# The short low-weight products of each up-projection block are issued before the long high-weight ones

## The chip, the cores and the metric

The kernel runs on one core of one Trainium2 chip. The metric is the device time of one execution, in microseconds (us). A core has a matrix engine (PE, with its weight loads shown as PEld), a vector engine (DVE), a scalar engine (ACT), a general engine (POOL), and queues that issue transfers from memory (SP and others). Each engine runs its own instructions in order; they wait for one another through semaphores.

## The reference

Two decoder layers on a sequence of 256 positions, model width 1024, all in float32. Each layer adds a half-step gated feed-forward network, then an attention mix, then a second gated feed-forward network (FFN). The part that matters here is the FFN, of hidden width 2816:

```python
def swiglu(t, w_gate, w_up, w_down):
    return (jax.nn.silu(t @ w_gate) * (t @ w_up)) @ w_down
...
x = x + 0.5 * swiglu(rmsnorm(x, ffn1_norm[l]), ffn1_w_gate[l], ffn1_w_up[l], ffn1_w_down[l])
...
x = x + 0.5 * swiglu(rmsnorm(x, ffn2_norm[l]), ffn2_w_gate[l], ffn2_w_up[l], ffn2_w_down[l])
```

So there are four FFNs in one execution.

## The kernel before

Every product is made of three, so that float32 accuracy is kept with a reduced-precision operand type (fp32r). Weights arrive in float32 in a ring of four buffers (`raw`, 128x1024 elements each); ACT rounds each of them to a high part (`whi`, L555), and DVE subtracts to get the low part (`wlo`, L905). The same is done for activations (`act_hi`, `act_lo`, which stand side by side in `acts`; `ht_hi`, `ht_lo` for the hidden layer). The product is high x high, plus high activations x low weights, plus low activations x high weights. The transfer of the next raw buffer waits until DVE has split the last one (`split_done`), and a slot for the parts is reused once PE has counted it as freed (`unit_freed`).

The hidden width is cut into 11 groups of 256 columns. Group 0 is computed with rows of positions as output (`up_rows`, 512 columns per matmul: gate and up side by side), one half of the positions (t = 0, 1) after the other; ACT applies silu (`silu_block`, L610), DVE multiplies by the up part (`gate_times_up`, L977), and PE transposes the product (`transpose_h`, L1371, two 128x128 transposes), after which ACT and DVE split the transposed product (L614, L982).

Groups 1 to 10 are computed already turned: the weights are the stationary operand and the activations of all 256 positions move. That is `columns`, which the change touches. One call makes one block: a 128-row piece of the gate (j = 0) or of the up product (j = 1) for piece c of group g, in one bank of the accumulation memory PE writes into. It is eight matmuls of 512 columns (the high weights against `acts`, whose columns 0 to 255 are the high and 256 to 511 the low activations), and eight of 256 columns (the low weights against `act_hi`, added to columns 0 to 255). There are 4 blocks in each of 10 groups in each of 4 FFNs: 160 blocks. When a block is done, ACT copies its columns 256 to 511 (L618, L626), DVE adds columns 0 to 255 to them (L987, L991), and the silu, the product and its split follow. `down` multiplies a hidden piece by the down weights: for one t six matmuls of 512 columns (three in `product`, L1316, L1319 and L1320, for each half of the output), so twelve for a piece.

The order is written out by hand. In each FFN, `ffn` on PE ends group 0 for t = 1 (`up_rows`), and then calls the first block of group 1, `columns(l, f, 1, 0, 0, ..., amid=lambda: transpose_h(l, f, 1))`. `amid` is a piece of other work that is issued between the two runs of eight matmuls: here the two transposes of group 0's hidden product for t = 1. Their weight loads wait for `h_ready`, which `gate_times_up` raises on DVE. On DVE the order there is: two weight splits (`split(at + 3, 0)`, `split(at + 3, 1)`), then `gate_times_up(l, f, 1)`, then a further split, then `ht_low(l, f, 1)`. The block itself waits at its start for the first of the two splits (`half_split`, L1312). The other 156 blocks have no such piece between their two runs. Groups 2 to 9 run in a loop of two groups a turn, with addresses and counts kept in registers.

Of the kernel before, what the change touches and what calls it, by code (L numbers as in the profile page):

```python
# [24 lines left out]
P = 128  # L25
D = 1024
SEQ = 256
# [86 lines left out]
def hybrid_trunk(nc, x_in, stream, norm_gains, norm_cols, small_gains, col_gains, rope, out):  # L114
    with ExitStack() as ctx:
        def sb(name, shape, dt=F32):
            return ctx.enter_context(nc.sbuf_tensor(name, shape, dt))

        def pb(name, shape):
            return ctx.enter_context(nc.psum_tensor(name, shape, F32))  # L120

        def sem(name):
            return ctx.enter_context(nc.semaphore(name))
# [9 lines left out]
        acts = sb("acts", [P, 2 * TB, KD, P], F32R)  # L133
        act_hi, act_lo = acts[:, 0:TB], acts[:, TB:2 * TB]
# [51 lines left out]
        UV = [pb(f"UV{t}", [P, 2, 512]) for t in range(TB)]  # L186
# [6 lines left out]
        unit_freed = sem("unit_freed")  # L193
# [142 lines left out]
        def whi_half(unit, half):  # L336
            return whi[:, SLOT[unit], half * HC:(half + 1) * HC]

        def wlo_half(unit, half):
            return wlo[:, SLOT[unit], half * HC:(half + 1) * HC]  # L340
# [968 lines left out]
        def _(pe):  # L1309
            def half_split(unit, half, i=0):  # L1310

                pe.wait_ge(split_done, i * 6 + (RAW + half_no(unit, half) + 1))  # L1312
# [61 lines left out]
            def columns(l, f, g, c, j, i=0, freed=0, amid=None):  # L1374

                unit = l * LU + FFN_AT[f] + 3 * g + c
                half_split(unit, j, i)
                for k in range(KD):
                    last = pe.matmul(UV[c][:, j, :], whi_half(unit, j)[:, k * P:(k + 1) * P], acts[:, :, k, :],  # L1379
                                     start=k == 0, stop=False, skip_group_check=True)  # L1380
                    if k == 0 and freed:
                        last.then_inc(unit_freed, freed)
                if amid:
                    amid()
                for k in range(KD):
                    last = pe.matmul(UV[c][:, j, 0:SEQ], wlo_half(unit, j)[:, k * P:(k + 1) * P], act_hi[:, :, k, :],  # L1386
                                     start=False, stop=k == KD - 1, skip_group_check=True)
                last.then_inc(block_done, 1)

# [18 lines left out]
            def ffn_step(l, f, g, i=0):  # L1408

                columns(l, f, g, 0, 0, i)  # L1410
                columns(l, f, g, 0, 1, i)
                down(l, f, g - 1, 1, 0, i, freed=1)
                down(l, f, g - 1, 1, 1, i)
                columns(l, f, g, 1, 0, i, freed=1)
                columns(l, f, g, 1, 1, i)
                down(l, f, g, 0, 0, i, freed=1)
                down(l, f, g, 0, 1, i)
# [395 lines left out]
```

## Time and profile before

| | |
|---|---|
| time, median of 3 runs | 937.29 us (937.19 to 937.37) |
| profiled execution, span from first to last instruction | 935.2 us |
| granted PE clock in the 40 slices | 9 or more tenths in each |
| PE busy | 922.3 us (99%), 4970 matmuls |
| PEld busy | 784.0 us (84%) |
| DVE busy | 624.9 us (67%) |
| ACT busy | 533.6 us (57%) |
| transfers | 165.43 MB, mean 177 GB/s |

The profiled execution has no separate device time of its own on the page: its span stands for it, 2.09 us below the median of the timed runs, which also hold what lies before the first and after the last instruction. A matmul's busy time in these views (0.39 us for 512 columns) overlaps the next one's, so how fast PE really goes is read from the distance between starts. A row that merges several instructions ("x8") gives the start of the first and the busy time from there to the end of the last; the distance to the start of the next row is the time that the run of matmuls took.

### The profile page before, as it was taken

To read this page: it belongs to the slowest core of one execution; us is meant where nothing else is said; L and a number is where in the kernel's file an instruction comes from. 1 tells how busy PE (TensorE), PEld (TensorE's weight loads), DVE (VectorE), ACT (ScalarE), POOL (GpSimd) and SP (SyncE) were. 2 spreads that over 40 slices of the span, in tenths; PEclk is the share of its full clock that TensorE was granted. 3 is DMA by queue.
4 is the path that set the end of the run, shared out by engine and by line. 5 is a ranking of instruction groups with operands and counts; after the bars stand their busy time and mean duration, and the time that the engine had idled before them with its cause. 6 is when DMAs were issued, how large, how long until landed. Compare 5 with 4: busy or idle time off the path is not lost.

```text
span 935.2 us, 14752 instructions
## 1 busy us (share of the span) xinstructions
PE 922.3 (99%) x4970; PEld 784.0 (84%) x4970; DVE 624.9 (67%) x937; ACT 533.6 (57%) x1034; POOL 74.6 (8%) x159
## 2 busy tenths in 40 slices
PE   7999999999999999999999999999999999999998
PEld 5888888888788888888888888888887888888887
DVE  5766666685887666666676666666858776666663
ACT  7655554566875555554555555555669565555551
POOL 3000000023320000000020000000342100000000
PEclk9999999999999999999999999999999999999999
DMA  7855555551064755555556555555501566555541
GB/s 290 267 184 191 191 185 196 179 184 65 23 223 156 250 183 190 192 189 193 180 160 239 197 183 189 193 189 175 199 1 65 199 207 207 194 185 193 188 157 46
DMA packets 45814, 165.43 MB, mean 177 GB/s; under 512 B 5296, under 2 KB 5296, under 8 KB 45776
## 3 DMA queue, kind: packets, MB, share of 16 engines
q1 hardware_dynamic: 44496, 160.98, 50.2%
q0 software_dynamic: 992, 3.42, 1.2%
q8 instruction: 23, 0.38, 0.2%
q10 hardware_dynamic: 288, 0.54, 0.1%
q14 instruction: 15, 0.12, 0.0%
HBM read 163.86 MB, written 1.05 MB: 176 GB/s over the span
## 4 chain that ended last, share of the span: by engine, by line
PE 92%; DVE 3%; ACT 2%; issue 1%; DMA 1%; DVEq 1%; POOL 0%; SPq 0%; POOLq 0%
PE UV L1379 31%; PE UV L1386 16%; PE A L1316 12%; PE A L1319 11%; PE A L1320 11%; PE UV L1316 2%; PE UV L1320 2%; PE UV L1319 2%; PE UV L1641 1%; PE UV L1331 1%; ACT work L791 1%; DMA raw<-stream 1%; DVE wlo L905 1%; PE UV L1622 1%; PE A L1608 0%
## 5 line engine op out<-in xcount | busy, mean ns | idle before, releaser
L905 DVE TENSOR_TENSOR wlo<-raw,whi 128x1024 fp32r<-128x1024 f32 x304 | 370.5, 1224 | 127.8 <-ACT whi L555 127.3
L555 ACT ACTIVATE whi<-raw 128x1024 fp32r<-128x1024 f32 x304 | 317.0, 1051 | 11.2 <-DMA raw<-stream 11.0
L1379 PE MATMUL UV<-acts,whi 128*128 128x512 f32 x1280 | 318.8, 391 | 0.0
L1379 PEld LDWEIGHTS UV<-acts,whi 128*128 128x128 f32 x1280 | 234.9, 188 | 46.8 <-DVE wlo L905 1.5
L1386 PEld LDWEIGHTS UV<-acts,wlo 128*128 128x128 f32 x1280 | 174.3, 190 | 12.1
L1386 PE MATMUL UV<-acts,wlo 128*128 128x256 f32 x1280 | 178.8, 283 | 0.0
L1316 PE MATMUL A<-whi,ht_hi 128*128 128x512 f32 x352 | 138.2, 392 | 0.0
L1319 PE MATMUL A<-wlo,ht_hi 128*128 128x512 f32 x352 | 137.9, 392 | 0.0
L1320 PE MATMUL A<-whi,ht_lo 128*128 128x512 f32 x352 | 137.0, 389 | 0.0
L630 ACT ACTIVATE ht_hi<-work 128x256 fp32r<-128x256 f32 x80 | 33.4, 418 | 121.9 <-DVE work L996 121.9
L626 ACT ACTIVATE work<-UV 128x256 f32<-128x256 f32 x80 | 30.7, 384 | 88.8 <-PE UV L1386 88.6
L618 ACT ACTIVATE work<-UV 128x256 f32<-128x256 f32 x80 | 30.7, 383 | 87.4 <-PE UV L1386 87.4
L1320 PEld LDWEIGHTS A<-whi,ht_lo 128*128 128x128 f32 x352 | 66.1, 188 | 14.4
L1316 PEld LDWEIGHTS A<-whi,ht_hi 128*128 128x128 f32 x352 | 66.4, 189 | 11.6
L1319 PEld LDWEIGHTS A<-wlo,ht_hi 128*128 128x128 f32 x352 | 66.4, 189 | 10.7
L991 DVE TENSOR_TENSOR work<-UV,work 128x256 f32<-128x256 f32 x80 | 34.0, 425 | 50.5 <-ACT work L626 50.5
L1001 DVE TENSOR_TENSOR ht_lo<-work,ht_hi 128x256 fp32r<-128x256 f32 x80 | 34.0, 425 | 38.7 <-ACT ht_hi L630 38.7
L1316 PE MATMUL A<-whi,acts 128*128 128x512 f32 x136 | 55.2, 406 | 0.0
L459 POOL TENSOR_TENSOR sums<-sums,consts 128x1 f32<-128x1 f32 x12 | 8.7, 722 | 579.5 <-ACT qkn L577 390.6
L1320 PE MATMUL A<-whi,acts 128*128 128x512 f32 x136 | 53.2, 392 | 0.0
L1319 PE MATMUL A<-wlo,acts 128*128 128x512 f32 x136 | 53.1, 390 | 0.0
L987 DVE TENSOR_TENSOR work<-UV,work 128x256 f32<-128x256 f32 x80 | 33.9, 424 | 24.3 <-ACT work L618 24.3
(217 smaller groups left out, 849.6 us busy)
## 6 DMA issues: line engine op xcount, KB each, us to landing
raw<-stream SPq DMA_DIRECT2D x304, 512.0 KB, 3.3
gain<-norm_gains POOLq DMA_DIRECT2D x5, 512.0 KB, 5.7
out<-x SPq DMA_DIRECT2D x4, 256.0 KB, 2.1
sgain<-small_gains POOLq DMA_DIRECT2D x2, 324.0 KB, 4.1
x<-x_in SPq DMA_DIRECT2D x1, 512.0 KB, 3.6
x<-x_in ACTq DMA_DIRECT2D x1, 512.0 KB, 7.5
cs<-rope POOLq DMA_DIRECT2D x1, 128.0 KB, 5.4
cgain<-col_gains POOLq DMA_DIRECT2D x2, 1.0 KB, 4.2
```

Of the source, the lines that this page charges most:

```text
L555: act.activation(whi_half(unit, half), raw[:, n % RAW, :], ACT.Copy).then_inc(hi_done, 1)
L618: act.activation(gate_b, UV[c][:, 0, SEQ:512], ACT.Copy).then_inc(gate_copied, 1)
L630: act.activation(wide_h(g, c)[0], heads(h_w, TB), ACT.Copy).then_inc(h_w_hi_done, 1)
L905: dve.tensor_tensor(wlo_half(unit, half), raw[:, n % RAW, :], whi_half(unit, half).bitcast(F32), ALU.subtract).then_inc(split_done, 1)
L987: dve.tensor_tensor(gate_s, UV[c][:, 0, 0:SEQ], gate_b, ALU.add).then_inc(gate_summed, 1)
L991: dve.tensor_tensor(up_s, UV[c][:, 1, 0:SEQ], up_b, ALU.add).then_inc(up_summed, 1)
L1001: dve.tensor_tensor(lo, heads(h_w, TB), hi.bitcast(F32), ALU.subtract).then_inc(h_w_split, 1)
L1316: first = pe.matmul(dst, hi, w_hi, start=start, stop=False, skip_group_check=True)
L1319: pe.matmul(dst, hi, w_lo, start=False, stop=False, skip_group_check=True)
L1320: return pe.matmul(dst, lo, w_hi, start=False, stop=stop, skip_group_check=True)
L1379: last = pe.matmul(UV[c][:, j, :], whi_half(unit, j)[:, k * P:(k + 1) * P], acts[:, :, k, :], start=k == 0, stop=False, skip_group_check=True)
L1386: last = pe.matmul(UV[c][:, j, 0:SEQ], wlo_half(unit, j)[:, k * P:(k + 1) * P], act_hi[:, :, k, :], start=False, stop=k == KD - 1, skip_gr ...
```

## The change

In `columns` the two runs of eight matmuls change places. The low-weight matmuls of 256 columns now come first and open the accumulation (`start`), and carry the count for a freed slot; then comes `amid`, where there is one; then the high-weight matmuls of 512 columns, the last of which closes the block and raises `block_done`. Nothing else is changed, on any engine.

```diff
@@ -1376,14 +1376,14 @@
                 unit = l * LU + FFN_AT[f] + 3 * g + c
                 half_split(unit, j, i)
                 for k in range(KD):
-                    last = pe.matmul(UV[c][:, j, :], whi_half(unit, j)[:, k * P:(k + 1) * P], acts[:, :, k, :],
-                                     start=k == 0, stop=False, skip_group_check=True)
+                    low = pe.matmul(UV[c][:, j, 0:SEQ], wlo_half(unit, j)[:, k * P:(k + 1) * P], act_hi[:, :, k, :],
+                                    start=k == 0, stop=False, skip_group_check=True)
                     if k == 0 and freed:
-                        last.then_inc(unit_freed, freed)
+                        low.then_inc(unit_freed, freed)
                 if amid:
                     amid()
                 for k in range(KD):
-                    last = pe.matmul(UV[c][:, j, 0:SEQ], wlo_half(unit, j)[:, k * P:(k + 1) * P], act_hi[:, :, k, :],
+                    last = pe.matmul(UV[c][:, j, :], whi_half(unit, j)[:, k * P:(k + 1) * P], acts[:, :, k, :],
                                      start=False, stop=k == KD - 1, skip_group_check=True)
                 last.then_inc(block_done, 1)
```

After the change line L1379 is the run of 256 columns and line L1386 the run of 512.

The first place is PE's row at the first block of group 1 in the first FFN, where group 0 ends (UV), the two transposes of the hidden product (`ident`, `work`) stand inside the block, and `down` (A) follows. Before:

```order
L1320 MATMUL UV<-whi,acts 128x512
L1379 MATMUL UV<-acts,whi 128x512 x8
L1371 MATMUL UV<-ident,work 128x128 x2
L1386 MATMUL UV<-acts,wlo 128x256 x8
L1316 MATMUL A<-whi,ht_hi 128x512
```

and PE's row at the same place now:

```order
L1320 MATMUL UV<-whi,acts 128x512
L1379 MATMUL UV<-acts,wlo 128x256 x8
L1371 MATMUL UV<-ident,work 128x128 x2
L1386 MATMUL UV<-acts,whi 128x512 x8
L1316 MATMUL A<-whi,ht_hi 128x512
```

The transposes stand at the same index of the row, but eight matmuls of 256 columns, and not of 512, are ahead of them.

The second place is PE's row in the loop over groups 2 to 9, at the gate and up blocks of one piece, between two calls of `down`; REGISTER_ALU keeps the counts. Before:

```order
L1320 MATMUL A<-whi,ht_lo 128x512
L1312 REGISTER_ALU
L1379 MATMUL UV<-acts,whi 128x512 x8
L1386 MATMUL UV<-acts,wlo 128x256 x8
L1312 REGISTER_ALU
L1379 MATMUL UV<-acts,whi 128x512 x8
L1386 MATMUL UV<-acts,wlo 128x256 x8
L1396 REGISTER_ALU
L1312 REGISTER_ALU
L1316 MATMUL A<-whi,ht_hi 128x512
```

and PE's row in the loop now:

```order
L1320 MATMUL A<-whi,ht_lo 128x512
L1312 REGISTER_ALU
L1379 MATMUL UV<-acts,wlo 128x256 x8
L1386 MATMUL UV<-acts,whi 128x512 x8
L1312 REGISTER_ALU
L1379 MATMUL UV<-acts,wlo 128x256 x8
L1386 MATMUL UV<-acts,whi 128x512 x8
L1396 REGISTER_ALU
L1312 REGISTER_ALU
L1316 MATMUL A<-whi,ht_hi 128x512
```

Here the runs only swap within their block; the register work stands at the same block limits. The rows of DVE, ACT, POOL and SP are the same before and after.

## Rows read from the trace of the kernel before

**Rows 1.** The page: busy time of the engines; chain that ended last, by engine.
```profile
PE 922.3 (99%) x4970; PEld 784.0 (84%) x4970; DVE 624.9 (67%) x937; ACT 533.6 (57%) x1034; POOL 74.6 (8%) x159
...
PE 92%; DVE 3%; ACT 2%; issue 1%; DMA 1%; DVEq 1%; POOL 0%; SPq 0%; POOLq 0%
```

**Rows 2.** Busy time by stretch: loop of the second FFN, and its start.
```profile
core 0: us, PE busy (x) PEld busy (x) DVE busy (x) ACT busy (x) POOL busy (x), PEclk, DMA share, GB/s
304.00:472.00 168.00, 168.00 (x888) 144.71 (x887) 108.53 (x146) 87.56 (x145) 2.03 (x5) 1.00 0.57 195
...
292.00:304.00 12.00, 11.81 (x60) 9.35 (x58) 8.49 (x11) 9.51 (x13) 0.00 (x0) 1.00 0.47 163
```

**Rows 3.** Timeline of PE in the loop: start us, us, engine, line, operation.
```profile
402.24 1.98 PE L1379 MATMUL UV<-acts,whi 128*128 128x512 f32 x8
404.06 1.11 PE L1386 MATMUL UV<-acts,wlo 128*128 128x256 f32 x8
405.01 2.00 PE L1379 MATMUL UV<-acts,whi 128*128 128x512 f32 x8
406.85 1.11 PE L1386 MATMUL UV<-acts,wlo 128*128 128x256 f32 x8
407.80 0.40 PE L1316 MATMUL A<-whi,ht_hi 128*128 128x512 f32 x1
...
410.55 0.62 PE L1379 MATMUL UV<-acts,whi 128*128 128x512 f32 x2
```

**Rows 4.** Timeline of all engines, first block of group 1, second FFN.
```profile
298.21 2.36 DVE L905 TENSOR_TENSOR wlo<-raw,whi 128x1024 fp32r<-128x1024 f32 x2 [0.52 <-ACT whi L555]
...
299.49 1.69 PEld L1379 LDWEIGHTS UV<-acts,whi 128*128 128x128 f32 x8 [0.34 <-DVE wlo L905]
299.49 2.11 PE L1379 MATMUL UV<-acts,whi 128*128 128x512 f32 x8
...
299.62 0.39 ACT L610 ACTIVATE work<-UV 128x256 f32<-128x256 f32 x1 [0.49 <-PE UV L1320]
...
300.49 0.41 DVE L977 TENSOR_TENSOR work<-work,UV 128x256 f32<-128x256 f32 x1
...
301.21 0.37 PEld L1371 LDWEIGHTS UV<-ident,work 128*128 128x128 f32 x2
301.44 0.38 PE L1371 MATMUL UV<-ident,work 128*128 128x128 f32 x2
...
301.57 1.20 PE L1386 MATMUL UV<-acts,wlo 128*128 128x256 f32 x8
...
302.27 0.43 DVE L982 TENSOR_TENSOR ht_lo<-UV,ht_hi 128x256 fp32r<-128x256 f32 x1
...
302.61 0.40 PE L1316 MATMUL A<-whi,ht_hi 128*128 128x512 f32 x1
```

**Rows 5.** Timeline of all engines, transposes for t = 0, first FFN.
```profile
20.97 0.42 DVE L977 TENSOR_TENSOR work<-work,UV 128x256 f32<-128x256 f32 x1 [0.90 <-ACT work L610]
...
21.45 0.20 PEld L1371 LDWEIGHTS UV<-ident,work 128*128 128x128 f32 x2 [0.24 <-DVE work L977]
21.48 0.41 PE L1371 MATMUL UV<-ident,work 128*128 128x128 f32 x2
...
21.64 0.48 PE L1316 MATMUL UV<-whi,acts 128*128 128x512 f32 x1
```

**Rows 6.** Timeline, the same block as in rows 4, first and last FFN.
```profile
24.67 1.69 PEld L1379 LDWEIGHTS UV<-acts,whi 128*128 128x128 f32 x8 [0.45 <-DVE wlo L905]
...
25.67 0.41 DVE L977 TENSOR_TENSOR work<-work,UV 128x256 f32<-128x256 f32 x1
...
759.92 1.68 PEld L1379 LDWEIGHTS UV<-acts,whi 128*128 128x128 f32 x8 [0.34 <-DVE wlo L905]
...
760.92 0.41 DVE L977 TENSOR_TENSOR work<-work,UV 128x256 f32<-128x256 f32 x1
```

## Prediction

> **What bounds the kernel now.** I read the page first: PE is busy for 922.3 of 935.2 us, and the chain of work that ended last lies on PE for 92% of the span [rows 1]. So every matmul that takes longer or starts later shows in the end. Then I read the busy time by stretch, to see whether PE ever waits. In the loop of an FFN it does not: 168.00 of 168.00 us, at a granted clock of 1.00, while DVE is busy for 108.53 us and ACT for 87.56 us [rows 2]. At the start of an FFN it does, a little: 11.81 of 12.00 us [rows 2]. The question is therefore in two parts: does the swap change how fast PE goes through a block, and does it make PE wait somewhere.
>
> Third, the timeline of PE in the loop, from which I take the pace by differences of starts. Eight matmuls of 512 columns take 404.06 - 402.24 = 1.82 us (227 ns each) when they follow `down`, and 406.85 - 405.01 = 1.84 us when they follow a run of 256 columns. Eight of 256 columns take 405.01 - 404.06 = 0.95 us, and 407.80 - 406.85 = 0.95 us again (119 ns each), whatever comes after [rows 3]. Twelve matmuls of `down` that follow a run of 256 columns take 410.55 - 407.80 = 2.75 us, against 12 x 0.227 = 2.72 us [rows 3]. So each run costs its own width, and one small extra of some 0.03 us is paid by whatever 512-column run comes after a 256-column run.
>
> Fourth, the timeline of all engines at the one block in each FFN that has the transposes inside it [rows 4]. PE waits there for a split (0.34 us before the first weight load) and starts at 299.49 us, call it T. The first weight load has nothing to hide behind, and the run reads 2.11 us where it reads 2.00 us in the loop [rows 3, 4], which is 0.11 us of exposed load. On DVE the second split of the pair must end first, and then `gate_times_up` (L977) runs from 300.49 for 0.41 us, to 300.90: T + 1.41 us. The weight load of the transposes, which needs that result, starts at 301.21, T + 1.72. So in the kernel before, the hidden product is ready 0.31 us before it is wanted: no wait. The distance from T to the end of L977 is 1.41 us in the first and in the last FFN too (25.67 + 0.41 - 24.67, and 760.92 + 0.41 - 759.92) [rows 6], since it is set by two DVE instructions in a row behind the split that releases T.
>
> **The change part by part.** *Pace of the blocks.* Nothing is added or removed: 1280 matmuls of each width. The extra of 0.03 us belongs to the step from 256 to 512 columns. Before, it stands at the end of each of 160 blocks (80 times before the up block, 80 times before `down`); now it stands in the middle of each of 160 blocks. 160 against 160: I cost this at 0. The bounds are that the extra belongs to the block limit, and is gone (-160 x 0.03 = -4.8 us), or that it is paid both inside and at the limit (+4.8 us). The nearest row is a block limit without a preceding 256-column run, at 402.24: no extra there [rows 3]. So it goes with the width, and I take 0.
>
> *End of a block.* What ACT and DVE wait for is `block_done`, on the last matmul. In the loop a 512-column run stays busy to 1.98 us, 0.16 us past the start of what follows, and a 256-column run to 1.11 us, also 0.16 us past it [rows 3]. The consumers see the same moment: 0. The count for a freed slot comes with a shorter first matmul, some 0.11 us earlier (0.227 - 0.119); it starts ACT splits sooner, off the path: 0.
>
> *The transposes in the middle of a block.* This is the term. Ahead of them stand now eight matmuls of 256 columns: PE would want them at T + 0.11 + 8 x 0.12 = T + 1.07 us, 0.87 us sooner than before (1.82 - 0.95). The hidden product is no sooner: T + 1.41. What the wait costs is calibrated by the only place where these transposes already wait for it, in the first FFN at t = 0: L977 ends at 20.97 + 0.42 = 21.39, the weight load starts at 21.45, 0.06 us later, and the next product's matmul is recorded at 21.64, 0.19 us after that load [rows 5]. Without a wait that matmul is recorded 0.13 us after the first transpose (301.44 to 301.57) [rows 4], so 0.06 us of weight load are exposed. The transposes can thus begin at T + 1.41 + 0.06 + 0.06 = T + 1.53, and PE stands still for 1.53 - 1.07 = 0.46 us.
>
> A second count goes from T to the first matmul of `down`. Before it is 302.61 - 299.49 = 3.12 us [rows 4]. Now: load of the transposes at T + 1.47, next matmul recorded 0.19 us later, then eight matmuls of 512 columns, 8 x 0.227 = 1.82, with 0.08 us more in the first, which is recorded early behind transposes (0.48 us busy in rows 5, 0.40 us in rows 3), and 0.02 for the step: 3.58 us. `down` then follows a 512-column run and saves its 0.03. That is 3.58 - 3.12 - 0.03 = 0.43 us. I take 0.45 us a place, between the two counts, and there are four such places, one in each FFN: 4 x 0.45 = 1.80 us. From below the term is bounded by 0 (the wait is absorbed), from above by the whole shift of the transposes, 4 x 0.87 = 3.5 us, since they cannot become later than L977 allows.
>
> Behind the waiting weight load on PE stands everything: the 512-column run, `down`, the rest of the FFN. Who waits for the transposes is ACT (L614) and DVE (L982, which ended at 302.70, while `down` for t = 1 wants it only after six matmuls of `down` for t = 0, 302.61 + 6 x 0.227 = 303.97 [rows 4]). Now the transposes are followed by the longer run, so that cover grows by 0.87 us. The splits on DVE go on while PE stands, so nothing new is late after it.
>
> *Sum.* 0 + 0 + 1.80 us on the span of 935.2 us, 937.0 us. The median of the runs shown is 937.29 us, 2.09 us above that span; I leave this distance alone and forecast 937.29 + 1.80 = 939.1 us, 0.19% more.
>
> The page "TensorE: Matmul & The Clock Gate" of the Trainium skill (section "Back-to-back issue gap") gives the distance of warm matmuls as columns / 2.4 plus 2.5 ns, so 109 ns for 256 columns and 216 ns for 512. The trace does not agree: 119 and 227 ns [rows 3]. By the page's figure the eight short matmuls would be over at T + 0.98, the wait would be 0.55 us and the sum 4 x 0.55 = 2.2 us, 939.5 us. The measurement decides, and this case gets no chance.
>
> **The rivals.**
> 1. *The wait is given back.* A delay of PE costs nothing if PE waits later for something that does not move with PE, a transfer or a split. Price: between 0 and 1.8 us, so 937.3 to 938.6 us. For it: PE idles for 935.2 - 922.3 = 12.9 us in all [rows 1]. Against it: none of it is in the loops [rows 2], and the stretches that have it, the starts of FFNs and the mix, begin with results of PE, so their chains move along.
> 2. *Faster: the extra belongs to the block limit.* At a limit there are semaphore waits and register work, which a 512-column run ahead may cover better than a 256-column run. Then 160 x 0.03 = 4.8 us go, against the 1.8 us: 934.3 us. It decides from 1.8 / 160 = 0.011 us a block on. Against it: the limit at 402.24, behind 512-column matmuls, pays nothing, and neither does the step from 512 to 256 columns [rows 3], so the rows cannot separate a step in width from a limit that follows short matmuls, but the pattern fits width alone.
> 3. *Much slower: PE has no lead at the start of a block.* With short matmuls right behind the register work, a weight load could come late. If one exposed load (0.11 us, rows 3 and 4) were paid at each of 160 starts, that is 17.6 us: 956.7 us; even a tenth of it would add as much as the forecast. For it: the change puts the work with least time per instruction where the waits are. Against it: twelve long matmuls or eight stand right ahead, whose loads idle.
>
> **How the numbers follow.** The forecast has 0.76, with its own range 938.7 to 939.5 (0.35 to 0.55 us a place). Given back has 0.12, the block limit 0.07, no lead 0.05. What can be told from no change is 0.2%, that is 1.87 us, up to 939.16; the forecast lies just below. Of its 0.76 I give 0.50 to within 0.2% and 0.26 to slower. With the first rival: same 0.62. Faster takes 0.06 of the second (0.01 more of it falls within: 0.63). Slower is 0.26 and the 0.05 of the third: 0.31. The range takes in rival 1 and a part of rivals 2 and 3: 936.9 to 940.2 us.
>
> **What would show it.** In the changed profile the weight load of the second pair of L1371 in each FFN (t = 1) has DVE L977 as releaser, with some 0.5 us idle, four times; the distance from T to the first matmul of `down` is 3.55 to 3.59 us instead of 3.12; a pair of runs in the loop still takes 2.77 to 2.79 us, with 0.95 for L1379 and 1.84 for L1386. I am wrong if a loop turn is shorter or longer by more than 0.1 us, if L977 ends sooner than T + 1.3, or if later waits of PE shrink by what the four places lost.

## The result and the profile after

The changed kernel takes 939.12 us (median of 17 runs, 938.46 to 940.27) against 937.36 us (17 runs, 936.8 to 938.63) for the kernel before: 1.0018 times the time, 95% interval 1.0012 to 1.0025. That is 1.76 us more; 939.1 us was predicted. The profiled execution spans 936.8 us, 1.6 us more than before. By the rows and experiments below, the loss lies in four places of less than half a microsecond each.

The page of the changed kernel, busy time and chain by engine, answers to [rows 1]:

```profile
PE 922.2 (98%) x4970; PEld 783.5 (84%) x4970; DVE 625.0 (67%) x937; ACT 533.9 (57%) x1034; POOL 74.6 (8%) x159
...
PE 90%; DVE 4%; ACT 3%; issue 1%; DMA 1%; DVEq 1%; POOL 0%; SPq 0%; ACTq 0%
```

PE does the same work in the same busy time (922.2 against 922.3 us) in a longer span: by these totals the loss is idle time and not pace. Part of the chain has gone from PE to DVE and ACT. The busy time by stretch says where, against [rows 2]:

```profile
304.00:472.00 168.00, 168.00 (x886) 144.75 (x885) 107.82 (x145) 87.61 (x144) 1.93 (x5) 1.00 0.58 195
292.00:304.00 12.00, 11.56 (x59) 8.99 (x58) 8.79 (x12) 9.59 (x13) 0.00 (x0) 1.00 0.52 159
```

The loop has no idle time on PE, as before. The start of the second FFN has 12.00 - 11.56 = 0.44 us of it, where it had 0.19. That is 0.25 us more and not the whole stall: the view counts the last short matmul as busy until 1.21 us after the run began (timeline of the second FFN below), while in the loop the next run starts 0.96 us after a short one.

The timeline of PE in the loop of the changed kernel (L1379 is now the run of 256 columns, L1386 that of 512), against [rows 3]:

```profile
402.89 1.12 PE L1379 MATMUL UV<-acts,wlo 128*128 128x256 f32 x8
403.85 2.00 PE L1386 MATMUL UV<-acts,whi 128*128 128x512 f32 x8
405.69 1.12 PE L1379 MATMUL UV<-acts,wlo 128*128 128x256 f32 x8
406.64 2.00 PE L1386 MATMUL UV<-acts,whi 128*128 128x512 f32 x8
408.48 0.39 PE L1316 MATMUL A<-whi,ht_hi 128*128 128x512 f32 x1
...
411.20 0.99 PE L1379 MATMUL UV<-acts,wlo 128*128 128x256 f32 x7
```

Short runs take 0.96 and 0.95 us, long runs 1.84 and 1.84. Both long runs now follow a short one and pay the small extra; `down`, which follows a long one, takes 411.20 - 408.48 = 2.72 us and pays nothing. A whole turn (a pair of blocks and the twelve matmuls of `down` behind it) is 411.20 - 402.89 = 8.31 us, and before it was 410.55 - 402.24 = 8.31 us. The swap has moved the extra and not changed it.

The timeline of all engines at the block with the transposes inside, second FFN, against [rows 4]:

```profile
299.69 1.01 PEld L1379 LDWEIGHTS UV<-acts,wlo 128*128 128x128 f32 x8 [0.34 <-DVE wlo L905]
299.69 1.21 PE L1379 MATMUL UV<-acts,wlo 128*128 128x256 f32 x8
...
300.69 0.41 DVE L977 TENSOR_TENSOR work<-work,UV 128x256 f32<-128x256 f32 x1
301.16 0.20 PEld L1371 LDWEIGHTS UV<-ident,work 128*128 128x128 f32 x2 [0.46 <-DVE work L977]
301.16 0.44 PE L1371 MATMUL UV<-ident,work 128*128 128x128 f32 x2 [0.25 <-DVE work L977]
...
301.35 2.09 PE L1386 MATMUL UV<-acts,whi 128*128 128x512 f32 x8
...
302.32 0.42 DVE L982 TENSOR_TENSOR ht_lo<-UV,ht_hi 128x256 fp32r<-128x256 f32 x1
...
303.29 0.39 PE L1316 MATMUL A<-whi,ht_hi 128*128 128x512 f32 x1
```

T, the end of the wait for the split, is 299.69. The product L977 ends at 301.10, T + 1.41, as before. The weight load of the transposes now waits for it, 0.46 us, and starts 0.06 us after its end; `down` begins at T + 3.60 us where it was T + 3.12. Before, the same load had no bracket behind it. DVE's L982, which follows the transposes, ends at 302.74, ahead of the first matmul of `down`, so that `down` does not wait for it. The rows for the first FFN, against [rows 6], read alike:

```profile
24.44 1.00 PEld L1379 LDWEIGHTS UV<-acts,wlo 128*128 128x128 f32 x8 [0.43 <-DVE wlo L905]
...
25.91 0.20 PEld L1371 LDWEIGHTS UV<-ident,work 128*128 128x128 f32 x2 [0.46 <-DVE work L977]
...
28.04 0.40 PE L1316 MATMUL A<-whi,ht_hi 128*128 128x512 f32 x1
```

28.04 - 24.44 = 3.60 us; in the third and fourth FFN it is 3.59 and 3.60 us. So each place loses 3.60 - 3.12 = 0.48 us, less the 0.03 us that `down` no longer pays: 0.45 us, 1.80 us in all. The span grew by 1.6 us and not 1.8 because T in the first FFN came 0.23 us earlier in this execution (24.44 against 24.67), ahead of anything that the change touches. T itself shows that the delay stays: against the kernel before it comes 0.23 us earlier in the first FFN, then 0.20, 0.64 and 1.09 us later in the next three. Each place adds some 0.44 us, and nothing is taken off between one and the next.

### The profile page after: what moved, and what is told of

Its sections match the earlier page's. It is cut to its first block, busy times and chain, and to the rows that moved or that the text cites. A ratio compares the mean times of both kernels' runs of the same rounds, so it can differ in the third digit from the quotient of the medians.

```text
span 936.8 us, 14752 instructions
## 1 busy us (share of the span) xinstructions
PE 922.2 (98%) x4970; PEld 783.5 (84%) x4970; DVE 625.0 (67%) x937; ACT 533.9 (57%) x1034; POOL 74.6 (8%) x159
## 4 chain that ended last, share of the span: by engine, by line
PE 90%; DVE 4%; ACT 3%; issue 1%; DMA 1%; DVEq 1%; POOL 0%; SPq 0%; ACTq 0%
PE UV L1386 31%; PE UV L1379 16%; PE A L1316 11%; PE A L1320 11%; PE A L1319 11%; DVE wlo L905 2%; PE UV L1316 1%; PE UV L1320 1%; PE UV L1319 1%; PE UV L1641 1%; PE UV L1331 1%; ACT work L791 1%; DMA raw<-stream 1%; ACT whi L555 1%; PE UV L1622 1%
## 5 line engine op out<-in xcount | busy, mean ns | idle before, releaser
L1386 PE MATMUL UV<-acts,whi 128*128 128x512 f32 x1280 | 320.9, 392 | 0.0
L1386 PEld LDWEIGHTS UV<-acts,whi 128*128 128x128 f32 x1280 | 230.2, 189 | 41.2
L1379 PEld LDWEIGHTS UV<-acts,wlo 128*128 128x128 f32 x1280 | 174.3, 190 | 13.6 <-DVE wlo L905 1.5
L1379 PE MATMUL UV<-acts,wlo 128*128 128x256 f32 x1280 | 178.9, 283 | 0.0
```

The source lines that it names most:

```text
L1379: low = pe.matmul(UV[c][:, j, 0:SEQ], wlo_half(unit, j)[:, k * P:(k + 1) * P], act_hi[:, :, k, :], start=k == 0, stop=False, skip_group_ch ...
```

## The experiments

In the diffs, which are shortened, `high` is the run of eight matmuls of 512 columns and `low` that of 256; each was put into a small function, so that lines are L1381 (high) and L1389 (low) in most of these kernels. Each kernel was timed against the kernel before on the same chip.

### 1. Swap the 156 blocks without transposes, or the four with them

```diff
-                low(range(KD), True); amid and amid(); last = high(range(KD), False)
+                if amid:
+                    high(range(KD), True); amid(); last = low(range(KD), False)
+                else:
+                    low(range(KD), True); last = high(range(KD), False)
```

That is the first kernel; the second has the condition turned round (`not amid`).

> The runs are swapped in the 156 blocks without transposes inside, and stand as before (512 columns first) in the four blocks that have them. Theory (the four waits are all of it): the time of the kernel before, 937.3 us within 0.3 us; the first matmul of `down` 3.1 us after T (the end of the wait for the split) in all four places, no idle time behind DVE L977 at t = 1. Rival A (the swap itself costs pace at 156 block limits, 1.8 / 156 = 0.012 us each): 939.0 us, and a gate and up pair in the loop longer than 5.58 us between the first matmul after `down` and the next `down`.

> The reverse: the runs are swapped in the four blocks with the transposes inside alone, the other 156 stand as before. Theory: all of the loss, 939.1 us (1.7 to 1.9 us over before), with some 0.46 us of idle weight load behind DVE L977 at each of the four places and 3.55 to 3.6 us from T to `down`. Rival A (pace at the other limits): 937.3 us. Rival B (part of the four waits is given back later): 937.5 to 938.6 us.

Measured: 156 blocks swapped, 937.30 us against 937.26 us, ratio 1.0001 (0.9992 to 1.0010). Four blocks swapped, 939.02 us against 937.26 us, ratio 1.0020 (1.0011 to 1.0029), 1.76 us. The timeline of the second at the second FFN:

```profile
300.31 1.02 PEld L1389 LDWEIGHTS UV<-acts,wlo 128*128 128x128 f32 x8 [0.33 <-DVE wlo L905]
...
301.31 0.41 DVE L977 TENSOR_TENSOR work<-work,UV 128x256 f32<-128x256 f32 x1
301.78 0.20 PEld L1371 LDWEIGHTS UV<-ident,work 128*128 128x128 f32 x2 [0.45 <-DVE work L977]
...
303.91 0.40 PE L1316 MATMUL A<-whi,ht_hi 128*128 128x512 f32 x1
```

The wait is there (0.45 us), and 303.91 - 300.31 = 3.60 us. In the first kernel the same place has no bracket on the transposes' load, and 302.73 - 299.61 = 3.12 us:

```profile
299.61 1.69 PEld L1381 LDWEIGHTS UV<-acts,whi 128*128 128x128 f32 x8 [0.34 <-DVE wlo L905]
...
301.33 0.37 PEld L1371 LDWEIGHTS UV<-ident,work 128*128 128x128 f32 x2
...
302.73 0.40 PE L1316 MATMUL A<-whi,ht_hi 128*128 128x512 f32 x1
```

In its loop, rows of PE:

```profile
402.36 1.12 PE L1389 MATMUL UV<-acts,wlo 128*128 128x256 f32 x8
...
407.95 0.39 PE L1316 MATMUL A<-whi,ht_hi 128*128 128x512 f32 x1
...
410.67 0.76 PE L1389 MATMUL UV<-acts,wlo 128*128 128x256 f32 x5
```

The pair of blocks takes 5.59 us, which by the mark set for rival A (longer than 5.58) would speak for it. The mark was badly chosen: `down` gives the 0.03 us back (2.72 us), and the turn of 410.67 - 402.36 = 8.31 us, the right thing to look at, is that of the kernel before. The time agrees. What follows: the four blocks carry the loss, the 156 others nothing that can be measured (the interval of the time alone would leave them up to 0.9 us; the turn is the same to 0.01 us).

### 2. Keep the swap, take the wait away

First the transposes stand four long matmuls later, in all else as changed:

```diff
                 low(range(KD), True)
+                high(range(4), False)
                 if amid:
                     amid()
-                last = high(range(KD), False)
+                last = high(range(4, KD), False)
```

> The runs are swapped in all blocks, and the transposes stand four matmuls of 512 columns later, in the middle of the second run. PE then wants them at T + 1.07 + 4 x 0.23 = T + 1.98 us, after the T + 1.53 at which they can start. Theory: no wait, 3.1 us from T to `down`, 937.3 us within 0.4 us (one more change from transposes to 512 columns may show 0.02 us a place). Rival A (the swap costs pace): 939.1 us as after the change.

Measured: 937.39 us against 937.26 us, ratio 1.0000 (0.9991 to 1.0009). At the second FFN:

```profile
299.37 1.01 PEld L1389 LDWEIGHTS UV<-acts,wlo 128*128 128x128 f32 x8 [0.33 <-DVE wlo L905]
...
301.12 0.37 PEld L1371 LDWEIGHTS UV<-ident,work 128*128 128x128 f32 x2
...
302.50 0.39 PE L1316 MATMUL A<-whi,ht_hi 128*128 128x512 f32 x1
```

No wait, and 3.13 us from T to `down`. Second, the transposes stay where the change has put them, and the product that they wait for is moved ahead of a weight split on DVE:

```diff
                 split(at + 3, 0)
-                split(at + 3, 1)
                 gate_times_up(l, f, 1)
+                split(at + 3, 1)
```

> The changed kernel with one thing moved on DVE: the product of silu and up part for t = 1 stands ahead of the second weight split and not behind it, in the four places. The product then waits only for silu on ACT, which ended at T + 0.52: DVE L977 from about T + 0.57 to T + 0.99, and the weight load of the transposes can start at T + 1.05, about when PE wants it (T + 0.96 to T + 1.07). Theory (the wait is for a product queued behind a split on DVE): 937.3 to 937.6 us, 0 to 0.1 us idle at each place. Rival C (the wait is set by something else than the order on DVE, silu or the bank of the accumulation memory): 939.1 us. The second split moves about 1 us later; if that is late for PE's up block, a wait of PE on L905 appears there.

Measured: 937.06 us against 937.26 us, ratio 0.9997 (0.9988 to 1.0006).

```profile
299.43 1.01 PEld L1379 LDWEIGHTS UV<-acts,wlo 128*128 128x128 f32 x8 [0.34 <-DVE wlo L905]
...
299.97 0.42 DVE L977 TENSOR_TENSOR work<-work,UV 128x256 f32<-128x256 f32 x1 [0.60 <-ACT work L610]
300.31 2.35 DVE L905 TENSOR_TENSOR wlo<-raw,whi 128x1024 fp32r<-128x1024 f32 x2
300.45 0.20 PEld L1371 LDWEIGHTS UV<-ident,work 128*128 128x128 f32 x2
...
302.57 0.39 PE L1316 MATMUL A<-whi,ht_hi 128*128 128x512 f32 x1
```

L977 ends at 300.39, T + 0.96 and not T + 1.41; it now waits only for silu on ACT. The transposes' load has no wait, and T to `down` is 3.14 us. The postponed split makes PE wait nowhere in these rows. Two different cures, on two engines, each bring the time back: the loss was this one wait, and what held the product was the split queued ahead of it on DVE.

### 3. More of the same wait

The changed kernel with the transposes ahead of both runs:

```diff
+                if amid:
+                    amid()
                 low(range(KD), True)
-                if amid:
-                    amid()
                 last = high(range(KD), False)
```

> The changed kernel with the transposes still earlier, ahead of both runs of the block, so that nothing covers the time from T to the product. Theory, as a dose: the transposes start at T + 1.53, then 0.22 us for the pair, 0.95 for the short run and 1.84 for the long one: `down` at T + 4.5 us against 3.1 before, 1.4 us lost at each of four places, 5.6 us over before: 942.9 us. Rival B (a delay of PE there is given back in part later): clearly less, 939 to 941.5 us.

Measured: 943.00 us against 937.19 us, ratio 1.0061 (1.0049 to 1.0073): 5.81 us, and 5.6 were expected. At the second FFN:

```profile
301.97 0.41 DVE L977 TENSOR_TENSOR work<-work,UV 128x256 f32<-128x256 f32 x1
...
302.50 0.20 PEld L1371 LDWEIGHTS UV<-ident,work 128*128 128x128 f32 x2 [1.86 <-DVE wlo L905]
302.53 0.41 PE L1371 MATMUL UV<-ident,work 128*128 128x128 f32 x2 [1.47 <-DVE work L977]
...
305.56 0.39 PE L1316 MATMUL A<-whi,ht_hi 128*128 128x512 f32 x1
```

The load of the transposes is now the first of the block, and its row holds both waits, for the split up to T and then for L977, under the name of the split. With L977 starting 1.00 us after T, as in every kernel that leaves the order on DVE as it was, T is 300.97 (302.50 - 1.86 = 300.64 is where its idle time begins, 0.33 us ahead of T, where the kernel before has 0.34), and `down` begins at T + 4.59 us, 1.47 us later than before. Four times 1.47, less four times the 0.03 of `down`, is 5.76 us. A delay of PE in this place comes through to the end one to one, within the noise; nothing of it is seen to be given back.

### 4. What the small extra is, and a version that beats both

Gate blocks with the long run first, up blocks with the short run first, so that a pair goes long, short, short, long:

```diff
-                low(range(KD), True); amid and amid(); last = high(range(KD), False)
+                if j == 0:
+                    high(range(KD), True); amid and amid(); last = low(range(KD), False)
+                else:
+                    low(range(KD), True); amid and amid(); last = high(range(KD), False)
```

> Gate blocks (j = 0) stand as before, 512 columns first; up blocks (j = 1) are swapped. The order of a pair is then long, short, short, long: one step from 256 to 512 columns in a pair and not two, and `down` follows a long run. The transposes are in a gate block, so no wait. Theory (a 512-column run pays 0.025 us after a 256-column run, and the first step from 512 to 256 columns gains 0.008 us; 80 pairs): 80 x 0.017 = 1.4 us less than before, 935.9 us, a pair in the loop 5.55 us and the twelve matmuls of `down` 2.72 us. Rival (the extra is tied to block limits or to a change of weights and moves elsewhere): 937.3 us.

Measured: 935.61 us (935.22 to 936.14) against 937.19 us (936.67 to 937.65), ratio 0.9982 (0.9973 to 0.9991): 1.58 us less than before, and 3.5 us less than the changed kernel. In the loop:

```profile
401.97 1.98 PE L1381 MATMUL UV<-acts,whi 128*128 128x512 f32 x8
403.79 2.08 PE L1389 MATMUL UV<-acts,wlo 128*128 128x256 f32 x16
405.70 2.00 PE L1381 MATMUL UV<-acts,whi 128*128 128x512 f32 x8
407.54 0.39 PE L1316 MATMUL A<-whi,ht_hi 128*128 128x512 f32 x1
...
410.26 1.98 PE L1381 MATMUL UV<-acts,whi 128*128 128x512 f32 x8
```

The pair takes 5.57 us (5.55 was expected, 5.56 before), `down` 2.72 us (2.75 before), the turn 8.29 us against 8.31. One step from short to long in a turn is paid now and not two. The 0.03 us that goes is that of `down`; the pair does not get shorter, as the expectation had it, but 0.01 us longer, since sixteen short matmuls in a row take 1.91 us and two runs of eight 2 x 0.95. In the first group after the transposes `down` stands between gate and up block, so two short runs meet in 76 of the 80 pairs: 76 x 0.02 = 1.5 us, against the 1.58 measured.

The last kernel alternates long and short matmuls within a block, with the transposes ahead of the last two:

```diff
                 for k in range(KD):
                     last = pe.matmul(UV[c][:, j, :], whi_half(unit, j)[:, k * P:(k + 1) * P], acts[:, :, k, :],
...
+                    last = pe.matmul(UV[c][:, j, 0:SEQ], wlo_half(unit, j)[:, k * P:(k + 1) * P], act_hi[:, :, k, :],
+                                     start=False, stop=k == KD - 1, skip_group_check=True)
```

> In each block long and short matmuls alternate, long first, eight times; the transposes stand ahead of the last pair but one matmul, so at T + 0.11 + 7 x 0.35 = T + 2.5 us, after the product is ready. It tells what the small extra is. Theory 1 (paid at every step from 256 to 512 columns, net 0.017 us): 8 steps a block and not 1, 7 x 160 x 0.017 = 19 us more than before, 956 us. Theory 2 (what a run of short matmuls runs up, paid by the run behind it over its first five matmuls, of which the first alone pays 0.006 us and the step back gains 0.007 us): the extra goes, 160 x 0.017 = 2.8 us less than before, 934.5 us.

Measured: 943.67 us against 937.19 us, ratio 1.0069 (1.0057 to 1.0082), 6.48 us more. Neither theory holds. In the loop, the first, second and sixteenth long matmul of a pair of blocks, and the `down` behind it (L1396 is long; L1400, not shown, is short):

```profile
404.66 0.39 PE L1396 MATMUL UV<-acts,whi 128*128 128x512 f32 x1
...
405.00 0.39 PE L1396 MATMUL UV<-acts,whi 128*128 128x512 f32 x1
...
409.95 0.40 PE L1396 MATMUL UV<-acts,whi 128*128 128x512 f32 x1
...
410.30 0.40 PE L1316 MATMUL A<-whi,ht_hi 128*128 128x512 f32 x1
```

The pair takes 5.64 us, 0.08 more than before; 80 times 0.08 is 6.4 us. From the second long matmul to the sixteenth, fourteen times one long and one short take 409.95 - 405.00 = 4.95 us, 0.354 us each; at the pace of plain runs it would be 0.227 + 0.119 = 0.346. That is some 8 ns for each step there and back, neither the 17 ns of theory 1 nor the gain of theory 2. A long matmul behind a single short one does pay, but less than a long run pays behind a run of eight. How it is made up inside PE these runs do not show.

## Why the prediction was right

- *Pace of the blocks, taken as 0.* Right: turn of 8.31 us in the kernel before, the changed kernel and the one with 156 blocks swapped, and 937.30 us for the last. Both bounds (4.8 us either way) are out. The reason given, that the extra goes with the step in width and not with the block limit, is borne out by the changed loop, where it stands in the middle of each block (1.84 us) and `down` is free of it (2.72 us). How large it is depends on what stands ahead: a step there and back costs some 0.02 us with runs of eight short matmuls (what the mirrored kernel saves a turn) and some 8 ns with single ones.
- *End of a block, freed slots, taken as 0.* Nothing in the times calls for more; they were not tried by themselves.
- *The transposes.* The term that carries the sum: 4 x 0.45 us predicted, 4 x (0.48 - 0.03) us measured. T to L977's end was 1.41 us as forecast, the wait for a result 0.06 us as in [rows 5], the idle weight load 0.46 us four times. From T to `down` 3.55 to 3.59 us was predicted, 3.59 to 3.60 us came. That PE would want the transposes at T + 1.07 shows where nothing holds them: with the product moved ahead on DVE their load starts at T + 1.02.
- *The figure of the page.* The Trainium skill ("TensorE: Matmul & The Clock Gate", section "Back-to-back issue gap") gives columns / 2.4 plus 2.5 ns as the gap of an isolated matmul, a condition that the prediction left out, so 109 ns for 256 columns. The changed kernel's trace does not agree either: the short run takes 0.95 us, 119 ns a matmul, and the wait was 0.46 us and not 0.55.
- *Rival 1, given back later.* Out: four swapped blocks lose all of the 1.76 us, with the larger dose 5.81 us come where the four places add up to 5.76, and T comes some 0.44 us later from FFN to FFN.
- *Rival 2, faster by the block limit.* Out as a mechanism. But its observation, that the extra follows short matmuls, was worth more than the forecast made of it: it is a cost that the order can halve, and the mirrored order does.
- *Rival 3, no lead at the start of a block.* Out: short runs at a block's start take 0.96 and 0.95 us.

## What to carry to other kernels

When an order is changed, look first for work that was put into the middle of the part that moves: its place in the list stays, but the time that covers its wait is now another run's. Compare when its operand is ready with when the engine comes to it, on one clock that starts at a shared event; here the transposes began at T + 1.95 (301.44 - 299.49, [rows 4]) and could have begun at T + 1.53 by the prediction's estimate, so 0.42 us of slack against 0.87 us taken away left 0.45 us of loss. The 0.31 us between the product and the weight load is not that slack: taken from 0.87 it would give 0.56. And where a wait comes from an operand queued behind less urgent work on another engine, look at the order there too: here moving that work cost nothing that the time shows (937.06 us against 937.26) and cured the wait as well as moving the transposes did.

## What was not expected of the hardware

Alternating matmuls of 512 and 256 columns cost 0.08 us in a pair of blocks, 32 matmuls (6.48 us in the whole kernel), while the same matmuls in runs of eight, mirrored so that short runs meet, saved 1.58 us. The extra of 0.02 to 0.03 us that a long run pays behind a short run stands alike within a bank (changed kernel, 1.84 us against 1.82), at a change of bank (before, gate to up, 1.84) and at a change of the output tile (before, up to `down`, 2.75 against 2.72).
